# Four pairs of output blocks with 15 seven-product sets, one weight sum of each set by an adding transfer

**Profile.** The page is one execution under the profiler, slowest core; times in us unless marked ns, Lnnn a source line. Parts: engine busy times, 40 slices in busy tenths (PEclk is TensorE's granted clock), DMA queues, the critical chain, the costliest instruction groups (busy, mean ns, idle before and its releaser), DMA issues.

```text
span 1504.9 us, 21424 instructions
## 1 busy us (share of the span) xinstructions
PE 1493.8 (99%) x6992; PEld 1229.2 (82%) x6992; DVE 1068.5 (71%) x1322; ACT 906.9 (60%) x1229; POOL 99.9 (7%) x148
## 2 busy tenths in 40 slices
PE   8999999999999999999999999999999999999998
PEld 7888888888888888888888888888888888888886
DVE  5665469899888895566555555455547899989977
ACT  6645476666766666666665455466567666656553
POOL 0000010111201110000000101000000000000000
PEclk9999999999999999999999999999999999999999
DMA  8565656565655656566565555554556666656775
GB/s 317 182 196 158 193 165 200 185 195 177 188 186 183 192 175 194 183 190 189 183 226 182 169 168 181 181 181 156 171 176 200 206 224 204 204 198 206 268 245 199
DMA packets 86714, 292.54 MB, mean 194 GB/s; under 512 B 9976, under 2 KB 13312, under 8 KB 86528
## 3 DMA queue, kind: packets, MB, share of 16 engines
q1 hardware_dynamic: 78480, 280.27, 58.0%
q10 hardware_dynamic: 8176, 11.54, 2.3%
HBM read 287.56 MB, written 4.20 MB: 194 GB/s over the span
## 4 chain that ended last, share of the span: by engine, by line
PE 96%; DMA 2%; DVE 1%; ACT 1%; issue 0%; ACTq 0%; SPq 0%; DVEq 0%
PE main L394 24%; PE main L396 24%; PE main L395 24%; PE main L677 3%; PE main L675 3%; PE main L676 3%; PE side L675 3%; PE side L677 3%; PE side L676 2%; DMA w_raw<-in_wall 1%; PE main L435 1%; PE main L581 1%; PE side L522 1%; PE main L533 1%; PE main L583 1%; PE side L614 0%
## 5 line engine op out<-in xcount | busy, mean ns | idle before, releaser
L1223 DVE TENSOR_TENSOR w_lo<-w_raw,w_hi 128x1024 fp32r<-128x1024 f32 x407 | 499.2, 1231 | 379.1 <-ACT w_hi L787 377.8
L787 ACT ACTIVATE w_hi<-w_raw 128x1024 fp32r<-128x1024 f32 x407 | 427.4, 1057 | 370.6 <-PE main L396 347.9
L394 PE MATMUL main<-w_hi,acts 128*128 128x512 f32 x1640 | 646.9, 394 | 0.6 <-DVE acts L1354 0.6
L396 PE MATMUL main<-w_hi,acts 128*128 128x512 f32 x1640 | 638.9, 390 | 0.0
L395 PE MATMUL main<-w_lo,acts 128*128 128x512 f32 x1640 | 638.4, 389 | 0.0
L394 PEld LDWEIGHTS main<-w_hi,acts 128*128 128x128 f32 x1640 | 307.9, 188 | 67.0 <-issue 3.7
L396 PEld LDWEIGHTS main<-w_hi,acts 128*128 128x128 f32 x1640 | 307.8, 188 | 65.1
L395 PEld LDWEIGHTS main<-w_lo,acts 128*128 128x128 f32 x1640 | 308.1, 188 | 62.2
L803 ACT ACTIVATE w_hi<-w_raw 128x1024 fp32r<-128x1024 f32 x67 | 70.9, 1061 | 68.7 <-PE side L677 49.7
L1699 DVE TENSOR_TENSOR w_lo<-w_raw,w_hi 128x1024 fp32r<-128x1024 f32 x67 | 81.2, 1221 | 6.9 <-ACT w_hi L803 5.0
L1913 POOL TENSOR_TENSOR scr<-scr 128x256 f32<-128x256 f32 x32 | 28.1, 879 | 438.6 <-ACT scr L892 438.6
(11 more groups left out here) (390 smaller groups left out, 1586.5 us busy)
## 6 DMA issues: line engine op xcount, KB each, us to landing
w_raw<-in_wall SPq DMA_DIRECT2D x463, 512.0 KB, 3.5
scr<-in_wall SPq DMA_DIRECT2D x36, 512.0 KB, 5.4
cross<-in_wall SPq DMA_DIRECT2D x12, 512.0 KB, 5.6
br<-in_x SPq DMA_DIRECT2D x16, 256.0 KB, 7.7
w_raw<-in_wglu SPq DMA_DIRECT2D x8, 512.0 KB, 3.3
out<-br SPq DMA_DIRECT2D x5, 512.0 KB, 2.7
vals<-in_x ACTq DMA_DIRECT2D x8, 256.0 KB, 4.2
br<-in_gpost ACTq DMA_DIRECT2D x8, 256.0 KB, 4.6
```

Source lines behind the costliest of these rows:

```text
L394: pe.matmul(main[:, bank0 + a, :], u_h, wh, start=(k == 0), stop=False)
L396: mm = pe.matmul(main[:, bank0 + a, :], u_l, wh, start=False, stop=(k == NK - 1))
L787: act.activation(w_hi[:, c % RING, :], w_raw[:, c % RING, :], ACT.Copy).then_inc(hi_ready, 1)
L1223: dve.tensor_tensor(w_lo[:, c % RING, :], w_raw[:, c % RING, :], w_hi[:, c % RING, :].bitcast(F32), ALU.subtract).then_inc(lo_ready, 1)
```

**Old kernel.**

| what | value |
|---|---|
| median of 3 runs | 1506.09 us (1505.84 to 1506.55) |
| profiled execution, its own time | 1506.58 us |
| its span in the trace | 1504.9 us |
| TensorE busy | 1493.8 us, 99%, 6992 matmuls |
| VectorE busy | 1068.5 us, 71% |
| ScalarE busy | 906.9 us, 60% |
| chain that ended last, share of TensorE | 96% |
| granted TensorE clock in all 40 slices | 0.9 or more |
| VectorE busy in the 200 us from 1260 on, for each 20 us | 18.0 to 19.5 us in the first nine, 13.2 us in the last |

**Task.**

```python
D_MODEL, SEQ = 4096, 256
def hybrid_layer(h, g_pre, w_in, ..., w_out, g_post):
    u = rmsnorm(h, g_pre)
    p = u @ w_in                  # (256 x 4096) @ (4096 x 12296)
    ...                           # four branches, each gated by SiLU of its own columns of p
    mixed = jnp.concatenate([o_fox, o_sb, o_ssm, o_lru], axis=-1) @ w_out   # (256 x 4096) @ (4096 x 4096)
    return h + rmsnorm(mixed, g_post)
```

**Modification.** All eight output blocks are now four pairs. The pairs have 2, 4, 5 and 4 seven-product sets (12 such sets before, 15 after), and a table lists the order of sets and plain groups. Of the sums of weights of a set, one (`b12 + b11`) is made by a transfer from GpSimd's queue that adds chunk b11 from memory onto the loaded chunk b12; VectorE makes the other three, with other signs, and the sums of the activations follow. A fifth group of activation sums (set 3) is made. Both halves of the last pair end in plain products of which the tail (eight chunks) keeps the order of the old last block; its second block's banks are now added to the sums of the pair by VectorE before the squares are taken. The loads of `g_post` and of x for the end move by some chunks.

```diff
-N_PAIRS = 3
-S_SETS = (0, 2, 4, 6)
+N_PAIRS = N_OUT_BLOCKS // 2
+COMB_SETS = (4, 6, 0, 2, 3)
+FULL = (0, both(1), 2, both(3), 4, both(5), 6, lower_first(7))
+GROUPS = ((one_column(0, 0), ((0, 4), (0, 5), (1, 0), (1, 1)), one_column(1, 2), both(3),
+           4, both(5), 6, lower_first(7)),
+          FULL,
+          (0, both(1), 2, 3, both(5), 4, 6, lower_first(7)),
+          (0, both(1), 2, 3, 4, one_column(0, 10)))
+TAIL = ((0, 14), (0, 15)) + tuple((1, c) for c in range(10, CH))
...
+                for j in RAW_ORDER if seven else range(RING):
+                    if g == 2:
...
+                    else:
+                        sp.wait_ge(lo_ready, OPS0 + raw_last_op(before_in_half(g), j) + 1)
...
+                if g in SEVENS and i in (T1, T2, T3, T4):
+                    sums = SEVENS.index(g)
+                    if i == T1:
+                        act.wait_ge(t1_in[sums % 2], 16 * (sums // 2 + 1))
+                    else:
+                        act.wait_ge(t_sum, 3 * sums + {T2: 1, T3: 2, T4: 3}[i])
...
-                if i == B11:
-                    dve.wait_ge(raw_in[2], 16 * (RAW0 + p * SETS // 2 + t // 2 + 1))
+                if i == B22:
+                    dve.wait_ge(t1_in[sums % 2], 16 * (sums // 2 + 1))
                     dve.wait_ge(lo_ready, OPS0 + m + 1)
-                    dve.tensor_tensor(b11, b12, b11, ALU.subtract).then_inc(t_sum, 1)
-                if i == B22:
-                    dve.wait_ge(t_sum, sums + 1)
-                    dve.tensor_tensor(b12, b22, b12, ALU.subtract).then_inc(t_sum, 1)
-                    dve.wait_ge(t_sum, sums + 2)
+                    dve.tensor_tensor(b22, b22, b12, ALU.add).then_inc(t_sum, 1)
+                    dve.wait_ge(t_sum, 3 * sums + 1)
+                    dve.tensor_tensor(b11, b22, b11, ALU.subtract).then_inc(t_sum, 1)
+                if i == B21:
+                    dve.wait_ge(t_sum, 3 * sums + 1)
                     dve.wait_ge(lo_ready, OPS0 + m + 1)
-                    dve.tensor_tensor(b22, b22, b11, ALU.subtract).then_inc(t_sum, 1)
-                if i == B21:
-                    dve.wait_ge(t_sum, sums + 3)
-                    dve.wait_ge(lo_ready, OPS0 + m + 1)
-                    dve.tensor_tensor(b21, b21, b22, ALU.subtract).then_inc(t_sum, 1)
+                    dve.tensor_tensor(b21, b21, b22, ALU.add).then_inc(t_sum, 1)
...
+            def last_sum(a):
+
+                part = mixed[:, a, pair_cols(N_PAIRS - 1, 1)]
+                dve.wait_ge(tm_done, N_IN_BLOCKS * (TT - 1) + a + 1)
+                dve.tensor_tensor(part, last_banks[a], part, ALU.add).then_inc(c_sum, 1)
...
+                if p == N_PAIRS - 1 and g == LAST_SEVEN[p] and i < RING:
+                    act.wait_ge(w_used, OPS0 + OP0[g - 1])
+                    late_weights(2 * i)
+                    late_weights(2 * i + 1)
...
+                if p == N_PAIRS - 1 and g == N_GROUPS - 1:
+                    weigh(EARLY_WEIGHS[i])
...
             for part in pieces[0:3]:
                 finish(part)
             last_weigh(0)
+            last_sum(1)
             finish(pieces[3])
             mean_square(1)
...
+            for sums, g in enumerate(SEVENS):
+                pool.wait_ge(raw_x[2] if half_of(g) else raw_in[2],
+                             16 * (raw_count(g) if half_of(g) else RAW0 + raw_count(g)))
+                c = 2 * KIND[g]
+                pool.dma_start(raw_at(g, 2), wall[B_OUT + 2 * PAIR_OF[g], :, c * CW:(c + 1) * CW],
+                               accum_op=ALU.add).then_inc(t1_in[sums % 2], 16)
```

More of the change, by code:

```diff
@@ L57 @@
 TAP0, CONV_B, B_R, B_I, LOG_A, B_GLU = 0, 4, 5, 6, 7, 8
-N_PAIRS = 3
-SETS = NK // (2 * KC)
-S_SETS = (0, 2, 4, 6)
-COMB_SETS = (0, 2, 4, 6)
+N_PAIRS = N_OUT_BLOCKS // 2
+COMB_SETS = (4, 6, 0, 2, 3)
+COMB_SCRATCH = (0, 0, 0, 1, 2)
+OVER_SOURCE = 3
+OVER_ROWS = (12, 14, 28, 30)
+COMB_PLACE = (0, 2, 4, 6)
 PAIR_RING = RING + 1
-S_OPS, N_OPS = 7, 4
+S_OPS = 7
 B11, B22, T1, B21, T3, T2, T4 = range(S_OPS)
-SET0 = [sum(S_OPS if n in S_SETS else N_OPS for n in range(t)) for t in range(SETS + 1)]
-PAIR_OPS = SET0[SETS]
@@ L69, with both, lower_first, one_column @@
-N_PAIR_OPS = N_PAIRS * PAIR_OPS
-OPS0 = B_OUT * CH + GLU_CH + CH
-RAW0 = (B_OUT * CH + GLU_CH + CH) // RING
+RAW_SLOT = {B11: 0, B22: 3, T1: 2, B21: 1, T3: 0, T2: 3, T4: 1}
+RAW_LAST = {0: T3, 1: T4, 2: T1, 3: T2}
+RAW_ORDER = (2, 0, 3, 1)
+def both(t):
+    return tuple((n, 2 * t + c) for n in range(2) for c in range(2))
+def lower_first(t):
+    return tuple((n, 2 * t + c) for n in (1, 0) for c in range(2))
+def one_column(n, c):
+    return tuple((n, c + i) for i in range(RING))
+FULL = (0, both(1), 2, both(3), 4, both(5), 6, lower_first(7))
@@ new lines @@
+GROUPS = ((one_column(0, 0), ((0, 4), (0, 5), (1, 0), (1, 1)), one_column(1, 2), both(3),
[4 more added lines that the diff above has]
+TAIL = ((0, 14), (0, 15)) + tuple((1, c) for c in range(10, CH))
+N_TAIL = len(TAIL)
+KIND = [kind for pair in GROUPS for kind in pair]
+PAIR_OF = [p for p, pair in enumerate(GROUPS) for _ in pair]
+N_GROUPS = len(KIND)
+GROUP0 = [PAIR_OF.index(p) for p in range(N_PAIRS)]
@@ L72 @@
+OP0 = [sum(S_OPS if isinstance(kind, int) else RING for kind in KIND[:n]) for n in range(N_GROUPS + 1)]
+N_OPS = OP0[N_GROUPS]
+SEVENS = [n for n in range(N_GROUPS) if isinstance(KIND[n], int)]
+LAST_SEVEN = [max(n for n in SEVENS if PAIR_OF[n] == p) for p in range(N_PAIRS)]
+OPS0 = B_OUT * CH + GLU_CH
+RAW0 = OPS0 // RING
+RING5_AT = 2 * RING
+SLOT_AT_END = (N_OPS - RING5_AT + RING) % PAIR_RING
 OUT_LAST = N_OUT_BLOCKS - 1
 OWN_SUMS = ((1, 0), (0, 0), (0, 1), (1, 1))
+EARLY_WEIGHS = (0, 1, 2, 4, 5, 6)
@@ L76, in op_place, with column_end @@
+OWN_SUMS_LAST = ((0, 0), (0, 1), (1, 0), (1, 1))
 def op_place(m):
[L77 to L87, removed]
+    n = max(g for g in range(N_GROUPS) if OP0[g] <= m)
+    return n, m - OP0[n]
+def column_end(p, n):
+    ends = [OP0[g] + i + 1 for g in range(N_GROUPS) if PAIR_OF[g] == p and not isinstance(KIND[g], int)
+            for i, (column, _) in enumerate(KIND[g]) if column == n]
+    return max(ends) if p < N_PAIRS - 1 else N_OPS + len([1 for column, _ in TAIL if column == 0])
@@ L90, in hybrid_trunk, with half_of, before_in_half, raw_count @@
+def half_of(g):
+    return 0 if g == 0 else (g + 1) % 2
+def before_in_half(g):
+    return g - 1 if g == 1 else g - 2
+def raw_count(g):
+    return 1 if g == 0 else (g - 1) // 2 + 2 if half_of(g) == 0 else g // 2
+def raw_last_op(g, j):
+    return OP0[g] + (RAW_LAST[j] if isinstance(KIND[g], int) else j)
+def raw_slot(g, i):
+    return RAW_SLOT[i] if isinstance(KIND[g], int) else i
 def hybrid_trunk(nc, x, par, bt, ct, wfg, wglu, wri, gpost, wall, out):
@@ L341, in _, with load_group @@
                     load(b + (c + RING) // CH, (c + RING) % CH)
[L342 to L355, removed]
+            def load_group(g):
+                seven = isinstance(KIND[g], int)
+                for j in RAW_ORDER if seven else range(RING):
+                    if g == 2:
@@ L366, in _ @@
-            for c in range(CH):
+                    else:
+                        sp.wait_ge(lo_ready, OPS0 + raw_last_op(before_in_half(g), j) + 1)
+                    n, c = (j // KC, 2 * KIND[g] + j % 2) if seven else KIND[g][j]
+                    sp.dma_start(raw_at(g, j), wall[B_OUT + 2 * PAIR_OF[g] + n, :, c * CW:(c + 1) * CW]
+                                 ).then_inc(raw_x[j] if half_of(g) else raw_in[j], 16)
+            for g in range(1, N_GROUPS):
+                load_group(g)
@@ L685, in comb_parts, with seven_set @@
                 return lambda kk: (both[:, kk, 0:P], both[:, kk, P:2 * P])
[L687 to L693, removed]
+            def seven_set(g):
+                m, p, t = OP0[g], PAIR_OF[g], KIND[g]
+                k0 = 2 * KC * t
+                first, last = g == min(n for n in SEVENS if PAIR_OF[n] == p), g == LAST_SEVEN[p]
+                border = p > 0 and g == GROUP0[p]
+                if p == 0:
+                    pe.wait_ge(mix_lo, k0 + 2 * KC)
+                if border:
+                    pe.wait_ge(p1_out, p)
@@ L712, in strassen_set @@
+                if border:
+                    pe.wait_ge(s_sum, 4 * p)
+                pair_product(m + T1, comb_parts(t, 0), P5_BANK, first, last).then_inc(w_used, 1)
+                if border:
+                    pe.wait_ge(c_sum, 4 * p - 2)
+                pair_product(m + B21, mixed_parts(k0 + KC, 0), P2_BANK, border, False).then_inc(w_used, 1)
                 pair_product(m + T3, comb_parts(t, 2), P7_BANK, first, last).then_inc(w_used, 1)
                 pair_product(m + T2, comb_parts(t, 1), P6_BANK, first, last).then_inc(w_used, 1)
-                if first and p > 0:
+                if border:
@@ new lines, in seven_set, with plain_group @@
+                pair_product(m + T4, mixed_parts(k0 + KC, 1), P4_BANK, border, False).then_inc(w_used, 1)
+            def plain_group(g):
+                p = PAIR_OF[g]
```

(197 more changed lines are left out.)

233 lines of the change are left out of this document (74 added, 159 removed).

**Effect.** About level: a run takes 0.15% more time than it did.

The changed kernel took 1509.07 us (median of 20 runs, 1508.11 to 1510.77) against 1506.64 us before (20 runs): the ratio is 1.0015, 95% interval 1.0009 to 1.0021. It is slower by 2.4 us.

A forecast was written before the change was run, and what follows sets the result against it. The prediction took TensorE to bound the output stage, with VectorE close behind. It summed 4.1 us saved and about 2.3 us given back to 1.8 us faster: 1504.3 us, range 1501.6 to 1508.0 us.

The forecast's parts named there:

- 18 matmuls at 0.227 us save 4.1 us: Output stage: three further seven-product sets save 6 matmuls each on TensorE, 4.1 us, all on the path.
- VectorE asks 36.6 us of a run of three sets where TensorE has 28.5: Sets 2, 3, 4 of the last pair: VectorE needs 36.6 us against TensorE's 28.5 us.
- the five slots that hold split weights give it some 6.8 us of lead: Last pair's run of three: slots worth some 6.8 us do not cover VectorE's excess over TensorE.
- 1 to 2 us of stall: Last pair's run of three sets: estimated time that TensorE waits for VectorE, 1 to 2 us.
- two sets in a row just pass: Runs of two adjacent seven-product sets, as in the third pair: should just pass, with no stall counted.
- One sum before the last squares, partly hidden by the matmuls that add x by an identity matrix: 0.6 us at the end: Kernel's end: one VectorE sum of 0.68 us before the last squares, partly hidden, costs 0.6 us.
- A little more if g_post, the weights of the last norm, is loaded too late for the multiplication by it: Last pair: g_post loads, issued by ScalarE in the run's last set, may arrive late for weighing; a little more stall.
- The adding transfers are hidden in a window of some 14 us: Seven-product sets: b12, loaded in 3.5 us and wanted about 19 us after its slot frees, leaves some 14 us.
- the strongest way named to the other side, a late transfer: All 15 sets: adding transfer 1 us over its window stops VectorE, most of 15 us lost, 1517 us; slower overall 0.14.

The follow-up runs named there:

- two kernels with the same sets and other details: The changed kernel with VectorE's last work in another order, 1510.10 us; and the changed kernel with g_post loaded a set earlier, 1509.53 us.

**Why the prediction was wrong.**

The main cause of the outcome is that VectorE cannot follow where seven-product sets are next to each other: TensorE stops for it for 5.0 us inside the pairs, against 1.2 us before, and with 1.6 us at the end of the kernel and 1 to 2 us in the tail that is more than the 4.1 us of matmuls saved. With VectorE's three sums of each set cut to 16 columns and nothing else touched, the gaps inside the pairs are 0.0 us and the kernel takes 1503.73 us instead of 1509.07; with the same code but no two seven-product sets adjacent (13 sets instead of 15) they are 0.0 us too, and it takes 1504.79 us.

- *18 matmuls at 0.227 us save 4.1 us.* Right: 6974 matmuls for 6992, and the step between two that wait for nothing is 0.227 us after as before.
- *VectorE asks 36.6 us of a run of three sets where TensorE has 28.5; the five slots that hold split weights give it some 6.8 us of lead; so 1 to 2 us of stall, and two sets in a row just pass.* That TensorE would wait here was right, but the size was not, and the term that failed is the lead of 6.8 us.

  In the run of three, the lead that the trace shows from the later part of its first set on is 2.9 us: a low part is done at 1437.83 us, and TensorE reads it from 1440.69 on. A slot is filled again only after the product that used it has ended, by 1.06 us of ScalarE and 1.22 of VectorE; of the four products in between, 4 x 6 x 0.227 = 5.4 us, some 2.9 us are left (an estimate from these rows, and it is what the trace shows). The two sums that VectorE then has to make in a row, 2.5 us, take nearly all of it: the next low part is done 0.13 us before its product. So the second set of the run lost 0.8 us, and the third, which starts with little lead, 2.3 us, 3.1 us in all; by the steps from one start to the next in the trace, VectorE asks an estimated 7 x 1.14 + 3 x 1.26 = 11.8 us for a set where TensorE has 9.5. The two runs of two lost 0.8 and 0.5 us, where none was counted. The remaining 0.5 of the 5.0 us lies in the first set of the last pair.

  TensorE stops at the low parts that stand right behind sums in VectorE's order: in the last set 1.17 us at the one behind two sums and 0.59 us at the one behind the third. The Trainium skill, "VectorE: DVE Perf Modes", the section on the TRN2 errata, gives a float32 sum of N columns as (N + 151)/0.96 ns, an estimate of 1,224 ns for 1024; the trace agrees, with 1,221 to 1,226 ns, so it was not the single duration that was off.
- *One sum before the last squares, partly hidden by the matmuls that add x by an identity matrix: 0.6 us at the end.* Mis-sized: 1.6 us. Each half of the 256 rows of the last block now needs a sum of 0.69 us on VectorE before its squares. The first half's whole chain on VectorE is pushed back, and the second half's sum waits behind it until 1496.98 us, 0.3 us after the identity matmuls began; the product with the diagonal matrix that scales the second half begins 3.7 us after that beginning instead of 2.6, when the identity matmuls have ended. Placing the second sum and the root earlier in VectorE's order gave 1510.10 us, because the finished pieces then came later.
- *A little more if g_post, the weights of the last norm, is loaded too late for the multiplication by it.* It was not late here: VectorE does not wait for it in the changed kernel. But the tail, the last eight chunks, which had no gaps before, has 2.2 us of them in the profiled execution, and 1.1 us in each of two kernels with the same sets and other details; the prediction counted none. They are 0.0 with the sets apart, and 0.8 with the sums cut. They stand before the last chunks of weights, and the step that is late there is the loads: ScalarE waits 15.2 us for them, in six waits, where the kernel before has no such wait (with the sets apart it is 8.2 us, and TensorE loses nothing). Loading g_post a set earlier left 1.1 us of them, and the kernel took 1509.53 us. Whether the loads of x (4 MB in the same time) make these chunks late, or their late issue behind a late VectorE, was not tried, and that stays open.
- *The adding transfers are hidden in a window of some 14 us.* Right in the outcome: they land in 7.6 us, and nothing waits for them. The window was smaller than counted, 10.8 to 15.4 us, and in two kernels with the same sets and other details one of the 15 took 9.7 and 10.6 us, so that VectorE waited 0.8 and 0.5 us for it. Putting the sum back on VectorE in all 15 sets took 1514.44 us, 5.4 us more, so the strongest way named to the other side, a late transfer, is not what happened. The kernel became slower in another way, and by less.

The sum with what was measured: 4.1 saved; 3.8 lost inside the pairs, 1.1 to 2.2 in the tail, 1.6 at the end: 2.4 us slower at the lower figure, which is the difference of the medians; that figure is from the traces of the two kernels with the same sets, since the trace of the changed kernel is of its slowest execution.

**What to carry to other kernels.**

Where two engines work in the same order with a few slots between them, compare their times over the longest run of costly items and not over the whole. Take the lead that the slots give from a trace (2.9 us here) and not from their number times the time of one product (6.8 us), and look at what stands directly ahead of the piece that is needed next. A kernel with less work of the busiest engine can be slower: 13 sets that alternate with plain groups beat 15 that do not by 4.3 us. And work taken off the second engine is worth much where that engine stops the first (5.4 us for 15 sums) and nearly nothing elsewhere (1.0 us for 13).

**What the runs showed of the hardware.**

A transfer that adds onto data already in the on-chip memory lands 7.6 us after its issue at 512 KB, while plain loads of that size in the same stretch took 4.3 to 6.6 us (medians by destination, 1190 to 1509 us), and it holds GpSimd for 0.86 us. The Trainium skill, "DMA: Bandwidth & Descriptors", in the section "SWDGE vs HWDGE vs iDMA", says that only GpSimd's queue can add during a transfer; the trace agrees so far that these 7.87 MB, and nothing else, went through a software queue.

Two sums of VectorE of which the second reads what the first wrote start 1.26 us apart; low parts that need nothing from each other start 1.14 us apart, though each shows 1.22 us. So a chain of sums costs a tenth more of VectorE than the same number of low parts.
